# Expert stage of a hybrid decoder step: weights loaded in halves, and the order of its last blocks

## The chip, the cores and the metric

The kernel runs on one core of one Trainium2 chip. TensorE (PE) multiplies; VectorE (DVE) and ScalarE (ACT) work on the results; GpSimd (POOL) issues gathers and scatters by index; SyncE (SP) issues the plain transfers. Sixteen DMA engines move the data, whoever issued the transfer. The metric is device microseconds of one execution, the median of several runs. Rows of the profile come from one further execution, whose times count from its first instruction.

## What is computed

One step of a decoder layer for 512 prompt tokens and 8 sample tokens: a norm, one input projection, two token mixers, their merge with a residual, then a mixture of experts and a final norm. All data are 32-bit floats. The change touches the experts alone:

```python
# x2d: 520 tokens x 1024; a router picks one of 4 groups, then 2 of its 8 experts
for e in range(N_EXPERTS):                                  # 32 experts
    h = jax.nn.silu(x2d @ moe_w_gate[e]) * (x2d @ moe_w_up[e])   # 1024 -> 256
    y = y + combine[:, e:e + 1] * (h @ moe_w_down[e])            # 256 -> 1024
x = x + y;  out = rms_norm(x, norm_final_w)
```

Only the two chosen experts of a token have a weight in `combine` that isn't zero, so each expert needs only its own tokens. Gate, up and down weights of one expert are 1 MiB each, 96 MiB for all.

## The kernel before

The tail phase (`phase_tail`) writes the normed tokens to DRAM, routes them and makes 32 **blocks**, one per expert, of 64 token slots each. Two neighbouring blocks are a **pair** of 128 rows. For a pair, GpSimd gathers the 128 rows from DRAM by an index list (L2299), and TensorE turns them (`turn`, L2476, eight 128x128 transposes) so that the model dimension lies on the partitions; ScalarE and VectorE copy one half each of the turned rows to SBUF (L2618, L2789).

Block k then goes through these steps:

- `gate_up` (L2484): 32 matmuls give gate and up, for 64 slots, in one PSUM buffer of two. It waits for the turned rows, for **both weight matrices of the expert on one semaphore** (`s_gate_up`, 32 counts a load, L2515), and for the product of block k-2.
- silu on ScalarE (L2630), product on VectorE (L2846), `turn_h` on TensorE (L2489), a copy on ScalarE (`hidden`, L2633).
- `down` (L2494): 8 matmuls. It waits for the copy, the down weights and the result of block k-2.
- `result` on VectorE (L2850) copies the output from PSUM to one of two buffers `yo`; it waits until the scatter of block k-2 has landed. GpSimd scatters the buffer to DRAM by index (L2304).

TensorE's written order in iteration k is gate_up(k); at odd k the turn of the next pair; down(k-1); turn_h(k). GpSimd's order for pair p is: wait for turn p, gather pair p+2, scatter blocks 2p-3 and 2p-2. VectorE's order in iteration k is product(k), at odd k its copy of the turned rows, result(k-1).

An expert with more than 64 tokens spills into an **overflow pass**. Its number of passes (at least one) is found early in the stage; each engine loads it into a register (`passes`, L2223 to L2225) after the last block and loops over it. In a pass the block is gate_up, silu, product, turn_h, hidden, down, result and scatter once more, with an expert found at run time; its rows are those of gather 16, turned at block 31, and its weights lie in the buffers SPARE and SPARE_D.

**Weights.** Gate and up have 7 buffers (SLOTS), down has 8 (DOWNS). SyncE issues expert k's gate and up when gate_up(k-7) has ended, then its down weights when down(k-8) has ended (L2253 to L2258). Experts 0 to 6 are loaded before the stage. In SBUF a partition p holds rows 8p to 8p+7 of gate, and of up, 1 KB each, 8 KB in one run. After the last expert come the pass's weights, then (L2266 to L2271) the residual rows and the final gain, 2.5 MiB.

**The end.** After the pass's scatter has landed, SyncE loads the scattered rows (L2273 to L2277) and the tokens' two expert outputs are summed with their weights. For two of the four token tiles TensorE does this with diagonal matrices, which VectorE writes after the last result (L2933). Norm and stores follow.

## Time and profile before

| | |
|---|---|
| median of 3 runs | 1119.31 us (1116.87 to 1123.56) |
| the profiled execution | 1114.2 us, span 1112.5 us |
| mean granted TensorE clock | 0.977 |
| TensorE matmul busy | 1024.0 us, 92% |
| VectorE, ScalarE, GpSimd busy | 566.7, 365.2, 442.1 us |
| HBM read, written | 172.72 MB, 17.55 MB |
| stretch of the expert blocks | about 840 to 1081 us |

Busy time counts instructions at work, by their modelled ends, and not waits on semaphores. The granted clock is a share of 2.4 GHz. The DMA share is the mean busy share of the sixteen engines; it can lie a little over 1. "L2484" is line 2484 of the kernel. In a timeline the brackets at a row's end hold the idle time ahead of it and what ended it; "issue" there means that no engine and no transfer that the profile follows was waited for, and weight loads are among those that it does not follow.

### The profile page before, as it was taken

How to read it: one execution, taken by the hardware profiler on the slowest of the kernel's cores; microseconds unless marked ns; L12 is line 12 of the kernel's file. 1: busy time of each engine (PE TensorE's matmuls, PEld its weight loads, DVE VectorE, ACT ScalarE, POOL GpSimd, SP SyncE). 2: the span in 40 equal slices, each digit the busy share in tenths (PEclk: the TensorE clock that was granted, in tenths of full speed). 3: DMA queues.
4: the chain of work that ended last, by engine and by line, in shares of the span. 5: the costliest groups of instructions: out<-in, count | busy, mean ns of one | idle time of the engine just before them, and what ended most of it. 6: DMA issues, size and time to landing. Idle time of an engine off the chain costs nothing. (4 is left out here: it accounts for less than half of the span.)

```text
span 1112.5 us, 24930 instructions
## 1 busy us (share of the span) xinstructions
PE 1024.0 (92%) x10501; PEld 774.8 (70%) x10501; DVE 566.7 (51%) x1200; ACT 365.2 (33%) x784; POOL 442.1 (40%) x457
## 2 busy tenths in 40 slices
PE   5999999789999999999999999999999999987873
PEld 5777777578888887888888888884575555454441
DVE  6577777555555644777645446333365222111116
ACT  3444544545555443444244450000112111110102
POOL 7646646254554424977653335410001232221110
PEclk9999999899999999999999999999999999988986
DMA  8022221120000007531242224407889999999945
GB/s 258 18 77 72 72 81 38 29 56 4 4 5 4 4 8 197 156 111 35 63 147 82 76 66 161 151 1 290 356 314 351 416 414 415 415 418 415 405 164 226
DMA packets 84792, 182.93 MB, mean 164 GB/s; under 512 B 9824, under 2 KB 59516, under 8 KB 75978
## 3 DMA queue, kind: packets, MB, share of 16 engines
q1 hardware_dynamic: 78173, 168.59, 41.5%
q0 software_dynamic: 5024, 8.36, 2.0%
q10 hardware_dynamic: 1485, 4.39, 1.0%
q8 instruction: 84, 1.38, 0.5%
q14 instruction: 26, 0.21, 0.1%
HBM read 172.72 MB, written 17.55 MB: 171 GB/s over the span
## 5 line engine op out<-in xcount | busy, mean ns | idle before, releaser
L2299 POOL DMA_INDIRECT tl_xn<-d_tok,ex_gidx x16 | 16.9, 1054 | 222.5 <-PE tl_psT L2476 122.3
L2850 DVE COPY tl_xn<-psv 128x512 f32<-128x512 f32 x33 | 22.8, 691 | 81.7 <-DMA d_y<-tl_xn,ex_sidx 62.3
L264 PE MATMUL psv<-xT,w_sum 128*128 128x260 f32 x256 | 61.6, 384 | 1.4 <-DVE uv_gu L1597 0.6
L226 POOL TENSOR_TENSOR w_sum<-w 128x512 f32<-128x512 f32 x16 | 21.2, 1327 | 94.0 <-PE mg_w L264 93.8
L2846 DVE SCALAR_TENSOR_TENSOR ex_sg<-tl_psA,ex_slot_rs,ex_sg 128x128 f32<-128x128 f32 x32 | 11.2, 350 | 92.3 <-ACT ex_sg L2630 92.2
L2630 ACT ACTIVATE ex_sg<-tl_psA,ex_slot_rs 128x128 f32<-128x128 f32 x32 | 11.8, 368 | 134.4 <-PE tl_psA L2484 134.4
L264 PEld LDWEIGHTS psv<-xT,w_sum 128*128 128x128 f32 x256 | 48.4, 190 | 9.9 <-issue 1.0
L1060 PE MATMUL ck_b<-ck_X,ck_V 64*64 64x64 f32 x1280 | 49.7, 222 | 2.6 <-issue 1.6
L264 PE MATMUL rk_ps<-xT,rk_w 128*128 128x260 f32 x208 | 50.2, 384 | 0.0
L2304 POOL DMA_INDIRECT d_y<-tl_xn,ex_sidx x32 | 32.0, 1000 | 42.7 <-PE tl_psT L2476 26.0
L264 PE MATMUL rk_ps<-xS,rk_w 128*128 128x260 f32 x200 | 48.6, 386 | 0.0
L1060 PEld LDWEIGHTS ck_b<-ck_X,ck_V 64*64 64x64 f32 x1280 | 42.9, 134 | 3.9 <-issue 3.7
L1059 PE MATMUL ck_b<-ck_V,ck_X 64*64 64x64 f32 x1024 | 39.7, 221 | 4.7 <-DVE ck_V L1254 3.2
L264 PEld LDWEIGHTS rk_ps<-xT,rk_w 128*128 128x128 f32 x208 | 39.3, 190 | 6.7 <-issue 0.8
L264 PEld LDWEIGHTS rk_ps<-xS,rk_w 128*128 128x128 f32 x200 | 37.4, 190 | 8.0 <-issue 2.5
L1254 DVE TENSOR_TENSOR ck_V<-psv,levels 128x256 f32<-128x256 f32 x40 | 16.8, 421 | 48.7 <-PE psv L1041 48.7
L1059 PEld LDWEIGHTS ck_b<-ck_V,ck_X 64*64 64x64 f32 x1024 | 34.5, 134 | 8.5 <-issue 7.0
L1187 ACT ACTIVATE ck_Z<-ck_b 128x256 f32<-128x256 f32 x64 | 24.5, 382 | 44.3 <-PE ck_b L1059 42.1
L982 POOL TENSOR_TENSOR ck_bk<-br_all,ck_pi 64x512 f32<-64x512 f32 x14 | 17.8, 1272 | 40.3 <-ACT ck_pi L1153 39.8
L264 PE MATMUL uv_psw<-xS,w_uv 128*128 128x260 f32 x128 | 30.7, 383 | 1.2 <-PEq L123 1.2
L264 PE MATMUL psv<-xT,w_uv 128*128 128x260 f32 x128 | 31.3, 387 | 0.0
L264 PE MATMUL psv<-xT,w 128*128 128x260 f32 x128 | 30.9, 384 | 0.0
(627 smaller groups left out, 2814.4 us busy)
## 6 DMA issues: line engine op xcount, KB each, us to landing
wd<-in_moe_w_down SPq DMA_DIRECT2D x13, 1024.0 KB
rk_w<-in_w_in SPq DMA_DIRECT2D x12, 1024.0 KB, 5.5
w_uv<-in_w_in SPq DMA_DIRECT2D x16, 512.0 KB, 5.3
w<-in_w_in SPq DMA_DIRECT2D x8, 1024.0 KB, 5.9
tl_x<-in_moe_w_down SPq DMA_DIRECT2D x8, 1024.0 KB
xT<-in_moe_w_gate SPq DMA_DIRECT2D x5, 1024.0 KB
xT<-in_moe_w_up SPq DMA_DIRECT2D x5, 1024.0 KB
bonus_all<-in_moe_w_gate SPq DMA_DIRECT2D x5, 1024.0 KB
```

The lines of the kernel that those rows point to most:

```text
L226: eng.tensor_tensor(w.t3, w.b22, w.b12, ALU.subtract).then_inc(sem, 1)
L264: ins = eng.matmul(bank[:, 0:TH], w[:, k, :], x[:, k, :], start=(first and k == 0), stop=(last and k == NK // 2 - 1), skip_group_check=True)
L982: eng.tensor_tensor(bk[rows, :, rows], m.br[rows, :, at], pi[rows, :, :], ALU.mult).then_inc(s_bk, 1)
L1059: new_z = eng.matmul(b64(bank[g][2])[own, n, :], X[at, p, :], V[at, p, :], start=True, stop=True)
L1060: new_x = eng.matmul(b64(bank[g][3])[other, n, :], V[at, p, :], X[at, p, :], start=True, stop=True)
L1187: eng.activation(Z[:, grp(g), :], b64(bank[g][2]), ACT.Copy).then_inc(s_z_e[g], 1)
L1254: eng.tensor_tensor(V[:, grp(g), :], b64(bank[g][1]), m.levels[:, lv + 1, :].unsqueeze(1).to_broadcast([P, GP, CH]), ALU.mult)\
L2299: eng.indirect_dma_start(out=xg[:, p % 2, :], out_offset=None, in_=m.d_tok, in_offset=bass.IndirectOffsetOnAxis(ap=gidx[:, p:p + 1], axis= ...
L2304: eng.indirect_dma_start(out=m.d_y2, out_offset=bass.IndirectOffsetOnAxis(ap=rows, axis=0), in_=yo[:, x, :], in_offset=None, bounds_check= ...
L2630: eng.activation(sg[:, out, :], psg[out][:, 0:P], ACT.Silu, scale=scale).then_inc(s_sg, 1)
L2846: eng.scalar_tensor_tensor(out=sg[:, out, :], in0=psg[out][:, P:2 * P], scalar=scale, in1=sg[:, out, :], op0=ALU.mult, op1=ALU.mult).then_ ...
L2850: eng.tensor_copy(yo[:, out, :], psd[out]).then_inc(s_yo, 1)
```

## The change

Gate and up are each loaded in two DMAs of four row groups (rows 0 to 3 and 4 to 7 of a partition's eight) instead of one, and each half of the pair has a semaphore of its own. `gate_up` waits for the first half at its first matmul and for the second at its fifth row group. GpSimd scatters blocks 2p-4 and 2p-3 ahead of the wait for turn p and of gather p+2. The rows of the overflow pass are turned in iteration 30 instead of 31 (`turned_at`). The diagonals are written in iteration 30, behind result 29, and the pass count is loaded into registers at block 16 (for GpSimd after gather 10).

```diff
@@ -2083,15 +2083,22 @@
 
 def load_gate_up(eng, m, a, x, expert):
 
-    for n, src in enumerate((a["moe_w_gate"], a["moe_w_up"])):
-        eng.dma_start(m.wgu[x][:, n], src[0, bass.ds(expert, 1)].rearrange("a (p k) f -> p (a k) f", p=P))\
-           .then_inc(m.s_gate_up[x], 16)
+    for half, sem in enumerate(m.s_gate_up[x]):
+        rows = slice(half * NK // 2, (half + 1) * NK // 2)
+        for n, src in enumerate((a["moe_w_gate"], a["moe_w_up"])):
+            eng.dma_start(m.wgu[x][:, n, rows, :],
+                          src[0, bass.ds(expert, 1)].rearrange("a (p k) f -> p (a k) f", p=P)[:, rows, :]).then_inc(sem, 16)
 
 
...
+
+
+def turned_at(k):
+
+    return NE // 2 if k == NE - 2 else k // 2 + 1 if k % 2 and k < NE - 1 else 0
 
 
 EMPTY = 1 << 14
@@ -2317,17 +2324,19 @@
             gather(2)
             eng.wait_ge(s_list, 2)
             for p in range(1, NE // 2 + 1):
-                eng.wait_ge(s_t, p + 1)
+                if p > 1:
+                    scatter_block(2 * p - 4)
+                    scatter_block(2 * p - 3)
                 if p + 2 <= NE // 2:
+                    eng.wait_ge(s_t, p + 1)
                     if p + 2 == NE // 2:
                         eng.wait_ge(s_list_x, 1)
                     gather(p + 2)
-                if p > 1:
-                    scatter_block(2 * p - 3)
-                scatter_block(2 * p - 2)
+                if p == NE // 4:
+                    n = passes(eng)
+            scatter_block(NE - 2)
             scatter_block(NE - 1)
 
-            n = passes(eng)
             with eng.Fori(0, n) as q:
                 eng.wait_ge(s_now, q * 2 + 1)
                 eng.sem_inc(s_gate, 1)
@@ -2477,9 +2486,11 @@
                                          m.ident[:, :])
                 last.then_inc(s_t, 1)
 
-            def gate_up(x, at, slots_of, out):
+            def gate_up(x, at, slots_of, out, loaded):
                 w = m.wgu[x].rearrange("p n k (h f) -> p k n h f", h=2)
                 for kk in range(NK):
+                    if kk % 4 == 0:
+                        eng.wait_ge(m.s_gate_up[x][kk // 4], loaded)
                     for h, rows in enumerate(halves_of):
                         last = eng.matmul(psg[out][rows, 0:DE].rearrange("s (n f) -> s n f", n=2),
                                           xgT[:, at, kk, slots_of], w[:, kk, :, h, :], start=(kk == 0), stop=(kk == NK - 1))
@@ -2512,18 +2523,19 @@
             eng.wait_ge(s_te2, NT)
             for k in range(NE):
                 eng.wait_ge(s_xgT, 2 * (k // 2) + 2)
-                eng.wait_ge(m.s_gate_up[k % SLOTS], 32 * (k // SLOTS + 1))
                 if k >= 2:
                     eng.wait_ge(s_h, k - 1)
-                gate_up(k % SLOTS, k // 2 % 2, halves_of[k % 2], k % 2)
-                if k % 2:
-                    turn_pair(k // 2 + 1)
+                gate_up(k % SLOTS, k // 2 % 2, halves_of[k % 2], k % 2, 32 * (k // SLOTS + 1))
+                if turned_at(k):
+                    turn_pair(turned_at(k))
                 if k:
                     down_block(k - 1)
                 eng.wait_ge(s_h, k + 1)
                 if k:
                     eng.wait_ge(s_hte, k)
                 turn_h(k % 2)
+                if k == NE // 2:
+                    n = passes(eng)
                 if k == 4:
                     eng.wait_ge(s_over, 1)
                     for j in range(NTT):
@@ -2535,12 +2547,10 @@
                     last.then_inc(s_listed_x, 1)
             down_block(NE - 1)
 
-            n = passes(eng)
             with eng.Fori(0, n) as q:
                 eng.wait_ge(s_xgT, q * 2 + (NE + 2))
-                eng.wait_ge(m.s_gate_up[SPARE], q * 32 + 160)
                 eng.wait_ge(s_h, q + NE)
-                gate_up(SPARE, 0, halves_of[0], 0)
+                gate_up(SPARE, 0, halves_of[0], 0, q * 32 + 160)
                 eng.wait_ge(s_h, q + (NE + 1))
                 eng.wait_ge(s_hte, q + NE)
                 turn_h(0)
@@ -2638,13 +2648,14 @@
                 silu(k % 2, slot_rs[:, k:k + 1])
                 if k == 26:
                     eng.sem_inc(s_gu_free, 1)
-                if k % 2:
-                    eng.wait_ge(s_t, k // 2 + 2)
-                    rows((k // 2 + 1) % 2)
+                if turned_at(k):
+                    eng.wait_ge(s_t, turned_at(k) + 1)
+                    rows(turned_at(k) % 2)
                 eng.wait_ge(s_ht, k + 1)
                 hidden(k % 2)
-
-            n = passes(eng)
+                if k == NE // 2:
+                    n = passes(eng)
+
             with eng.Fori(0, n) as q:
                 eng.wait_ge(s_now, q * 2 + 1)
                 eng.wait_ge(s_gu, q + (NE + 1))
@@ -2912,13 +2923,21 @@
                 do(eng.tensor_scalar(xidx[:, 0:EXTRA], xidx[:, 0:EXTRA], -1 - PITCH, None, ALU.bitwise_and))
                 eng.tensor_copy(gidx[:, NE // 2:NE // 2 + 1], xidx[:, 0:1]).then_inc(s_list_x, 1)
 
+            def diagonals():
+                eng.wait_ge(s_gu, NE - 4)
+                for d, j in enumerate((0, 2)):
+                    for c in range(2):
+                        step.did(eng.tensor_scalar(diag[:, d, c, :], m.ident[:, :], m.weight[:, c, at[j]:at[j] + 1], None, ALU.mult))
+                step.wait()
+                eng.sem_inc(s_diag, 1)
+
             weights()
             for k in range(NE):
                 eng.wait_ge(s_sg, k + 1)
                 product(k % 2, slot_rs[:, k:k + 1])
-                if k % 2:
-                    eng.wait_ge(s_t, k // 2 + 2)
-                    turned((k // 2 + 1) % 2)
+                if turned_at(k):
+                    eng.wait_ge(s_t, turned_at(k) + 1)
+                    turned(turned_at(k) % 2)
                 if k:
                     result_block(k - 1)
                 if k == 0:
@@ -2927,14 +2946,11 @@
                     overflow_lists()
                 if k == 6:
                     extra_indices()
+                if k == NE // 2:
+                    n = passes(eng)
+                if k == NE - 2:
+                    diagonals()
             result_block(NE - 1)
-            for d, j in enumerate((0, 2)):
-                for c in range(2):
-                    step.did(eng.tensor_scalar(diag[:, d, c, :], m.ident[:, :], m.weight[:, c, at[j]:at[j] + 1], None, ALU.mult))
-            step.wait()
-            eng.sem_inc(s_diag, 1)
-
-            n = passes(eng)
             with eng.Fori(0, n) as q:
                 eng.tensor_copy(rs_now[:, :], slot_rs[:, bass.ds(q + NE, 1)])
                 eng.tensor_copy(gidx_now[0:CAP, :], xidx[0:CAP, bass.ds(q + 1, 1)]).then_inc(s_now, 1)
@@ -3026,7 +3042,7 @@
         m.s_wkv = whole.enter_context(nc.semaphore("s_wkv"))
         m.s_rt = whole.enter_context(nc.semaphore("s_rt"))
         m.s_w_out = whole.enter_context(nc.semaphore("s_w_out"))
-        m.s_gate_up = [whole.enter_context(nc.semaphore(f"s_gate_up{x}")) for x in range(SLOTS)]
+        m.s_gate_up = [[whole.enter_context(nc.semaphore(f"s_gate_up{x}{half}")) for half in range(2)] for x in range(SLOTS)]
         m.s_down = [whole.enter_context(nc.semaphore(f"s_down{x}")) for x in range(DOWNS)]
         m.ident, m.below, m.ones = (sb(n, [P, P]) for n in ("ident", "below", "ones"))
         m.vecs = sb("vecs", [P, NVEC])
```

## Rows read from the trace of the kernel before

**Rows 1.** Page: busy line of TensorE, and the packets of the run by size.

```profile
PE 1024.0 (92%) x10501; PEld 774.8 (70%) x10501; DVE 566.7 (51%) x1200; ACT 365.2 (33%) x784; POOL 442.1 (40%) x457
DMA packets 84792, 182.93 MB, mean 164 GB/s; under 512 B 9824, under 2 KB 59516, under 8 KB 75978
```

**Rows 2.** Windows of 20 us: engines' busy time, granted clock, DMA share, GB/s.

```profile
core 0: us, PE busy (x) PEld busy (x) DVE busy (x) ACT busy (x) POOL busy (x), PEclk, DMA share, GB/s
860.00:880.00 20.00, 20.00 (x179) 11.27 (x176) 4.51 (x8) 3.13 (x8) 5.13 (x6) 1.00 1.02 420
1020.00:1040.00 20.00, 15.24 (x97) 7.95 (x93) 2.85 (x6) 2.17 (x6) 3.05 (x3) 0.91 1.02 415
```

**Rows 3.** Waits, 840 to 1112: us in total, times, longest.

```profile
PE tl_psA L2484 <- issue: 17.1, 6, 3.2
```

**Rows 4.** Chain of waits: start us, us, what.

```profile
970.56 2.73 issue
1054.75 2.60 issue
1057.35 5.36 PE tl_psA L2484 x32
```

**Rows 5.** Timeline of TensorE: start, us, instruction group, idle before it.

```profile
1062.64 1.09 PE L2476 MATMUL tl_psT<-ident,tl_xn 128*128 128x128 f32 x8
1063.66 1.94 PE L2494 MATMUL psv<-tl_xnT,ex_hT 128*64 128x512 f32 x8
1065.53 0.33 PE L2489 MATMUL tl_psC<-ident,ex_sg 128*128 128x128 f32 x1
1066.23 1.94 PE L2494 MATMUL psv<-wd_last,ex_hT 128*64 128x512 f32 x8 [0.37 <-ACT ex_hT L2633]
1068.00 3.62 PE L2484 MATMUL tl_psA<-mg,tl_xn 128*64 128x256 f32 x32
1075.44 3.51 PE L2494 MATMUL psv<-wd,ex_hT 128*64 128x512 f32 x8 [0.55 <-ACT ex_hT L2633]
```

**Rows 6.** Windows of 2 and 4 us, columns as in rows 2.

```profile
838.00:840.00 2.00, 0.76 (x24) 0.62 (x22) 1.74 (x8) 1.97 (x4) 0.00 (x0) 1.00 0.69 203
1058.00:1060.00 2.00, 2.00 (x14) 1.39 (x11) 0.00 (x0) 0.00 (x0) 0.00 (x0) 0.54 1.02 408
1070.00:1074.00 4.00, 1.62 (x16) 0.80 (x12) 1.76 (x7) 0.25 (x1) 0.98 (x1) 1.00 0.22 86
```

**Rows 7.** Timeline of SyncE's queue: issues of transfers.

```profile
844.37 0.34 SPq L2087 DMA_DIRECT2D xT<-in_moe_w_gate  x1
1031.36 2.96 SPq L2087 DMA_DIRECT2D w_expert<-in_moe_w_up  x1
```

**Rows 8.** Timeline of GpSimd, VectorE and ScalarE at the stage's end.

```profile
1064.51 0.98 POOL L2304 DMA_INDIRECT d_y<-tl_xn,ex_sidx  x1 [13.10 <-PE tl_psT L2476]
1070.60 0.69 DVE L2850 COPY tl_xn<-psv 128x512 f32<-128x512 f32 x1 [4.26 <-DMA d_y<-tl_xn,ex_sidx]
1071.20 0.87 DVE L2933 TENSOR_SCALAR spare<-ident,weight 128x128 f32<-128x128 f32 x4
1073.35 0.15 DVE L2939 COPY ex_rs_now<-ex_slot_rs 128x1 f32 x1 [1.27 <-issue]
1073.75 0.37 ACT L2630 ACTIVATE ex_sg<-tl_psA,ex_rs_now 128x128 f32<-128x128 f32 x1 [7.58 <-DVE ex_gidx_now L2940]
1080.80 1.00 POOL L2304 DMA_INDIRECT d_y<-tl_xn,ex_sidx_now  x1 [5.29 <-DVE tl_xn L2850]
```

**Rows 9.** Queue q1 in 870:1040, 590:620, 870:872, 1038:1040: packets, MB, share.

```profile
q1 hardware_dynamic: 11353, 63.84, 91.3%
q1 hardware_dynamic: 2062, 2.08, 21.5%
q1 hardware_dynamic: 110, 0.76, 91.0%
q1 hardware_dynamic: 110, 0.59, 71.2%
```

## Prediction

> **What bounds the kernel now.** I read the page's busy line first: TensorE is busy for 92% of the span [rows 1], which says only that the expert stage has to be read by stretches. The windows come next [rows 2]: at 860 to 880 us TensorE is busy for the full 20 us, and at 1020 to 1040 for 15.24 of 20 with a granted clock of 0.91, while the DMA share is 1.02 in both. So from 860 on all 16 DMA engines are full; TensorE lives on the seven experts loaded ahead and then catches up. The waits show where [rows 3]: six times TensorE waits ahead of gate_up with no engine as releaser, 17.1 us in all. The chain gives the first at 970.56 and the last at 1054.75 [rows 4]. They stand ahead of the odd blocks 21 to 31, each behind a long PE turn, and what gate_up waits for there is its weights. After such a wait gate_up takes 5.36 us where a running TensorE takes 3.62 [rows 4, 5], because the granted clock is down to 0.54 in its first part, near the lower of TensorE's two levels, 1.2 GHz [rows 6]. From the end of the first of these waits to that of the last are 1057.35 - 970.56 - 2.73 = 84.06 us for five pairs: 16.8 us a pair, 8.4 an expert.
>
> SyncE's rows [rows 7] show whether earlier issue would help. [...] The weights of block 31 were issued by 1034.32 and used at 1057.35: 23 us of transfers stand ahead of TensorE, so no buffer freed sooner brings a byte sooner. Weights of expert 31 arrive when the DMA engines have worked off everything before them. That arrival and the tail behind it set the end.
>
> The tail, in the timelines [rows 5, 8]: gate_up(31) to 1062.71, turn of the overflow rows 1.09, down(30) at 1063.66, down(31) at 1066.23, gate_up of the overflow pass 1068.00 to 1071.62. Its silu starts only at 1073.75, though: VectorE's copy of block 31's result stood 4.26 us for a scatter that GpSimd issued at 1064.51, after the turn, and then came the diagonals (0.87) and the register load (up to 1.27 ahead of the next copy). From that silu to the pass's scatter at 1080.80 are 7.05 us, with down at 3.51 on a let-down clock.
>
> **The change part by part.**
>
> *Halves, the price.* A 1 MiB gate load is 128 runs of 8 KB: 84792 - 75978 = 8814 packets of 8 KB or more in the run [rows 1], and 33 experts x 2 x 128 make 8448 of them. A half load is 128 runs of 4 KB, so the same bytes go in twice the packets. What does a packet cost beside its bytes? On queue q1 from 870 to 1040 us, 11353 packets with 63.84 MB took 91.3% of 16 x 170 us = 2483 us, 218.7 ns at 5623 B each; in 590 to 620, 2062 packets with 2.08 MB took 103.2 us, 50.0 ns at 1009 B [rows 9]. The line through both has 36.6 ns per KB and 13.1 ns per packet. A least-squares fit over the 85 windows of 2 us between 870 and 1040 (first and last in [rows 9]) gives 37.3 ns per KB and 8.7 ns per packet. I take 8.7, since all its windows are of this stage: 314.5 ns for 8 KB, 161.6 ns for 4 KB. Gate and up of one expert are 256 packets more, and two more DMAs with 16 completions each are 32 more: 288 x 8.7 / 16 = 0.157 us per expert. Experts 7 to 31, which are issued from 844.37 on [rows 7], go through the full engines: 25 x 0.157 = **3.9 us later arrival** of block 31's last weights, 1057.35 + 3.9 = 1061.25. The bounds: 0, if the price overlaps in the engines; 25 x 288 x 13.1 / 16 = 5.9.
>
> *Halves, the gain.* An engine's share of the last half is 16 packets, 2.59 us, so the first half arrives at 1058.66 and is multiplied (3.62 / 2 = 1.81) by 1060.47. The second starts at 1061.25 and ends at 1063.06, against 1062.71 before. The halves thus give back 3.55 (5.36 less 1.81) of what their packets cost; at this point the change is 0.35 us behind. The added wait inside gate_up has LDWEIGHTS and matmuls of the same block queued behind it; it costs TensorE between 0 and the 0.37 us that it sat ahead of down(31) for ScalarE [rows 5] (the nearest row), 33 x 0.37 = 12 at most, of which all but the last two lies in the 17.1 us of waits [rows 3]. I take 0 for those two, at most 0.7.
>
> A page of the Trainium skill speaks against halves: "DMA: Bandwidth & Descriptors" (Anatomy of one DMA, and Bandwidth) has about 2.0 us per DMA beside bytes at 436 GB/s, and the rule to batch to 1 MiB. By that, as an estimate, an expert's three 1 MiB loads would take 13.2 us now, and the two added DMAs 4 us more for each expert, some 100 us in all. The trace disagrees: an expert passes in 8.4 us [rows 4], so the fixed part overlaps in the full queue.
>
> *Turn in block 30.* Its rows are gathered two pairs ahead, as all are. The 1.09 us move from behind block 31's weights to ahead of them, where TensorE waits anyway: block 30's last weights arrive 8.4 before, at 1052.85, and with half a gate_up (1.81), the turn (1.09), down(29) (1.94) and turn_h (0.33) [rows 5] it is done at 1058.0, ahead of 1058.66. Without that cover the turn would cost its 1.09 as now. ScalarE's and VectorE's copies (one each) move along into the same gap. So down(30) starts at 1063.06 instead of 1063.66, **0.6 sooner**, and gate_up of the pass could start 4.34 later as before (1068.00 - 1063.66), at 1067.4. Its weights: down 31 takes 2.59, the first half 2.59, the second 2.59, so they are there at 1066.4 and 1069.0. It ends at 1067.4 + 3.62 = 1071.0.
>
> *Scatters sooner.* Scatter 29 now goes out when its result is copied (1052.85 + 1.81 + 1.09 + 1.94 + 0.69 = 1058.4), and lands by 1064.5 even at the 6.1 us from 1064.51 to the end of VectorE's wait at 1070.60 [rows 8]. The copy of block 31 then waits for down(31) alone: 1066.23 + 1.94 - 0.6 = 1067.6. In the other direction the gathers now stand behind two scatters on GpSimd, each waiting for a result. Result 2p-3 is ahead of product(2p-1) in VectorE's order and so done before turn p; its buffer was scattered a pair earlier, 16.8 us, against 6.1 to land. The gather loses nothing but one or two issues of 1 us; if it lost 6 us it would still have two pairs.
>
> *Diagonals and register loads.* The diagonals run at block 30 in VectorE's idle time; the loads of the pass count run at block 16, at most 1.27 us on TensorE too, at a time when its lead over the weights covers it (2.73 us of wait at 970.56 remain to be shortened). From result to the pass's first copy VectorE took 2.75 (1070.60 to 1073.35) and needs 1.9 without the diagonals: 1069.5, ahead of 1071.0. **Silu at 1071.05 instead of 1073.75: 2.7 sooner.**
>
> *After the silu.* 7.05 us if down runs at 3.51; 5.48 if at 1.94. TensorE then idles for some 1.7 us, with a turn in it, ahead of down. An idle share of 1.24 in 2 us at 838 left the clock at 1.00, and 2.60 us brought it to 0.54 [rows 4, 6]; 1.7 is nearer the first, so I take 5.48: scatter at 1076.5, **4.3 sooner**. The final loads, whose stream ran dry at about 1074 [rows 6], now end at 1077.9, and so the scatter lands beside their rest: between 0 and 1.4 us, I take 0.5. What follows is as before.
>
> The sum: 2.7 + 1.6 - 0.5 = **3.8 us sooner**. Against the profiled execution (1114.2, span 1112.5) that is 1110.4. That execution lies 5.1 below the median of the runs, 1119.31; I take the gain off the median: **1115.5**.
>
> **The rivals.**
>
> *B, packets are free.* The engines overlap the price, block 31's weights arrive at 1057.35 as now. Then gate_up(31) ends at 1059.2, the pass's weights are complete 3 x 2.59 later than block 31's, at 1065.1, its gate_up ends at 1066.9 and the scatter goes out at 1066.95 + 5.48 = 1072.4: 8.4 sooner, less 0.5 as above, 1111.4. For it: the DMA share is above 1, so packets do overlap by 2%. Against: both fits have a price well above zero.
>
> *C, the tail stays on the low clock.* The second half of block 31 and of the pass take half of 5.36 - 3.62 more each, and down 3.51: 0.9 + 0.9 + 1.6 = 3.4 of the 3.8 are gone, 1118.9. For it: today every wait of this stretch ends in a clock of 0.54; against: the waits become less than 1 us each.
>
> *D, the added DMAs hold up the engines (slower).* Should a DMA take engine time of its own at its start or end, the place is the full stretch from 844 to 1057 and there are 50 more of them. At SyncE's 0.34 us for an unhindered issue [rows 7], that is 17.0 us, net 13.2, 1132.5. It turns the sign from 3.8 / 50 = 0.08 us per DMA on. For it: nothing in the rows shows twice as many DMAs in this stretch. Against it: a share of 1.02 leaves no gap between today's three DMAs per 8.4 us. [...]
>
> *E, the halves go in 1 KB runs.* Then the change does not do what it says: 2048 packets x 50.0 ns / 16 = 6.4 us per expert instead of 16 x 314.5 ns = 5.03, and 25 x 1.37 = 34 us later, some 1150. Against it: today's eight rows of 1 KB already go as one packet of 8 KB.
>
> **How the numbers follow.** Forecast 0.50 (its own range 1113 to 1118), B 0.20, C 0.18, D 0.09, E 0.03. The bound of 0.5% is 5.6 us, about what a measurement can tell from none. Faster than that: B, and a fifth of the forecast (the low price of packets): 0.30. Slower: D and E, 0.12. The rest 0.58. The range from 1109 to 1122 takes in B and C with the spread of the runs and leaves out D and E.
>
> **What would show it.** In the changed trace: 4 KB packets and q1's time per MB up by about 2% (0.157 us on the 7.62 of an expert's three loads); gate_up of block 31 in two pieces, its end within a microsecond of 1063; no turn behind it; VectorE's copy of result 31 without a wait on a scatter; silu of the pass some 0.1 us behind its gate_up; a scatter of the pass near 1076.5. The prediction is wrong if the last weights arrive no later than now (B) or over 6 us later (D), or if the tail behind them is not shorter.

## The result, and the profile after

The changed kernel takes **1108.59 us**, median of 20 runs (1105.16 to 1114.16). The kernel before, run beside it, takes 1115.11 us, median of 20 runs (1110.43 to 1123.56). The ratio is 0.9941, with a 95% interval of [0.9924, 0.9959]: 4.6 to 8.5 us sooner on 1115.11. The forecast was 1115.5, no change that can be measured, with a range from 1109.0; the time lies 0.4 us below the range. The profiled execution took 1112.6 us, with a span of 1110.9, which is 4.0 above that median; for that reason the comparison below counts from the start of the stage.

The page of the changed kernel, busy line and packets:

```profile
PE 1020.0 (92%) x10501; PEld 769.2 (69%) x10501; DVE 567.3 (51%) x1200; ACT 365.2 (33%) x784; POOL 441.8 (40%) x457
DMA packets 94296, 182.94 MB, mean 165 GB/s; under 512 B 10880, under 2 KB 60572, under 8 KB 93930
```

Against [rows 1] there are 94296 - 84792 = 9504 packets more, which is exactly 33 experts x 288, and 1056 = 33 x 32 of them are under 512 B, the completions of two more DMAs per expert. The loads do go in 4 KB runs: only 94296 - 93930 = 366 packets of 8 KB or more are left. So rival E is out.

Windows of 20 us of the changed kernel (columns as in [rows 2]), and below them queue q1 from 870 to 1040 us (packets, MB, share):

```profile
860.00:880.00 20.00, 20.00 (x179) 11.45 (x178) 4.18 (x8) 3.13 (x8) 4.82 (x5) 1.00 1.03 410
1020.00:1040.00 20.00, 15.54 (x115) 8.42 (x113) 2.77 (x5) 1.89 (x5) 3.80 (x4) 1.00 1.03 406
```

```profile
DMA packets 20626, 69.22 MB, mean 407 GB/s; under 512 B 3746, under 2 KB 3746, under 8 KB 20615
q1 hardware_dynamic: 16842, 62.50, 92.1%
```

The engines stay full, but they carry less: 410 and 406 GB/s where [rows 2] have 420 and 415, and in 170 us q1 moved 62.50 MB where it moved 63.84 [rows 9], 2.1% less. That is the price of the split, seen as bandwidth. The granted clock in 1020 to 1040 is 1.00, where it was 0.91.

Waits of TensorE in the changed kernel from 840 to 1112 us (total, times, longest):

```profile
PE tl_psA L2495 <- DMA bonus_all<-in_moe_w_up: 4.2, 4, 2.5
PE tl_psA L2495 <- DMA xT<-in_moe_w_up: 4.0, 4, 2.3
PE tl_psA L2495 <- DMA r_all<-in_moe_w_up: 4.0, 4, 2.5
PE tl_psA L2495 <- DMA spare<-in_moe_w_up: 3.9, 4, 2.2
PE tl_psA L2495 <- DMA w_lo<-in_moe_w_up: 3.1, 2, 2.5
...
PE tl_psA L2495 <- DMA w_expert<-in_moe_w_up: 2.3, 4, 0.7
```

[Rows 3] had six waits of up to 3.2 us and no releaser; here are 22 of 21.5 us in all ahead of the 32 blocks (and four short ones, 1.6 us, in the pass), none over 2.5, and each names the load that it waits for. TensorE still waits for weights, in smaller pieces.

The timeline of the changed kernel, first gate_up of the stage and then its end (start us, us, instruction group, idle before it and its releaser):

```profile
842.55 3.67 PE L2495 MATMUL tl_psA<-xT,tl_xn 128*64 128x256 f32 x32
...
1060.99 1.95 PE L2495 MATMUL tl_psA<-w_expert,tl_xn 128*64 128x256 f32 x16 [0.55 <-DMA w_expert<-in_moe_w_up]
1061.69 0.98 POOL L2311 DMA_INDIRECT d_y<-tl_xn,ex_sidx  x1 [6.99 <-DVE tl_xn L2861]
1063.47 1.95 PE L2495 MATMUL tl_psA<-w_expert,tl_xn 128*64 128x256 f32 x16 [0.53 <-DMA w_expert<-in_moe_w_up]
1065.25 1.89 PE L2505 MATMUL psv<-tl_xnT,ex_hT 128*64 128x512 f32 x8
1067.76 1.94 PE L2505 MATMUL psv<-wd_last,ex_hT 128*64 128x512 f32 x8 [0.37 <-ACT ex_hT L2643]
1069.74 0.69 DVE L2861 COPY tl_xn<-psv 128x512 f32<-128x512 f32 x1 [1.87 <-PE psv L2505]
1070.35 0.14 DVE L2955 COPY ex_rs_now<-ex_slot_rs 128x1 f32 x1
1071.71 1.95 PE L2495 MATMUL tl_psA<-mg,tl_xn 128*64 128x256 f32 x16 [0.28 <-DMA mg<-in_moe_w_up]
1073.70 0.37 ACT L2640 ACTIVATE ex_sg<-tl_psA,ex_rs_now 128x128 f32<-128x128 f32 x1 [5.99 <-PE tl_psA L2495]
1075.39 1.94 PE L2505 MATMUL psv<-wd,ex_hT 128*64 128x512 f32 x8 [0.55 <-ACT ex_hT L2643]
1079.17 1.00 POOL L2311 DMA_INDIRECT d_y<-tl_xn,ex_sidx_now  x1 [5.68 <-DVE tl_xn L2861]
```

Read beside [rows 5, 8], step by step. Gate_up(31) comes in two pieces of 1.95, with the second one's weights there at 1063.47. No turn stands behind it. VectorE's copy of result 31 waits for TensorE (1.87) and no longer for a scatter. The register copy follows at once. The silu starts 0.04 behind the pass's gate_up, and down runs in 1.94. That gate_up now waits for its own weights ("mg") and for nothing else. So the serial tail is gone; what is late next is the load.

### The profile page after: what moved, and what is told of

Same layout as the page of the kernel before. It is cut to its first block and busy times, and to the rows that moved or that the text cites. A ratio compares the mean times of both kernels' runs of the same rounds, so it can differ in the third digit from the quotient of the medians.

```text
span 1110.9 us, 24997 instructions
## 1 busy us (share of the span) xinstructions
PE 1020.0 (92%) x10501; PEld 769.2 (69%) x10501; DVE 567.3 (51%) x1200; ACT 365.2 (33%) x784; POOL 441.8 (40%) x457
## 2 busy tenths in 40 slices
DMA packets 94296, 182.94 MB, mean 165 GB/s; under 512 B 10880, under 2 KB 60572, under 8 KB 93930
## 5 line engine op out<-in xcount | busy, mean ns | idle before, releaser
L982 POOL TENSOR_TENSOR ck_bk<-br_all,ck_pi 64x512 f32<-64x512 f32 x14 | 17.8, 1270 | 40.1 <-ACT ck_pi L1153 39.6
```

The costliest lines, as they stand in the source:

```text
L982: eng.tensor_tensor(bk[rows, :, rows], m.br[rows, :, at], pi[rows, :, :], ALU.mult).then_inc(s_bk, 1)
```

## The experiments

All marks below are microseconds from the start of the stage's first gate_up (842.55 in the timeline above) in the one profiled execution of each kernel. "Weights 31" is the start of the last piece of gate_up(31), whose weights come last; "silu" and "scatter" are those of the overflow pass; "end" is the end of the span. Each timed ratio is against the kernel before, in runs on the same chip.

| kernel | stage starts | weights 31 | silu | scatter | end | timed, ratio [95%] |
|---|---|---|---|---|---|---|
| before | 840.66 | 216.69 | 233.09 | 240.14 | 271.84 | |
| before, e12, e13, e14 | 841.06, 838.11, 839.12 | 217.15, 217.68, 215.07 | 233.42, 233.98, 231.09 | 240.50, 241.35, 238.46 | 272.34, 274.09, 271.18 | |
| changed | 842.55 | 220.92 | 231.15 | 236.62 | 268.35 | 0.9941 [0.9924, 0.9959] |
| changed, e9, e15 | 838.46, 846.70 | 221.48, 220.02 | 231.47, 229.98 | 236.93, 235.45 | 268.04, 266.90 | 0.9945 [0.9919, 0.9972] (e9) |
| e1 halves only | 837.91 | 220.74 | 233.78 | 240.60 | 272.09 | 1.0021 [0.9990, 1.0051] |
| e2 tail only | 837.99 | 214.77 | 226.74 | 232.22 | 265.11 | 0.9952 [0.9927, 0.9976] |
| e3, e10 late halves | 837.88, 840.38 | 217.88, 218.32 | 227.83, 228.27 | 233.30, 233.77 | 263.92, 266.92 | 0.9919 [0.9891, 0.9947], 0.9930 [0.9894, 0.9965] |
| e4 halves, one wait | 840.66 | 220.80 | 232.48 | 237.95 | 271.44 | 0.9990 [0.9965, 1.0015] |
| e5 turn only | 843.85 | 218.13 | 229.59 | 235.07 | 268.65 | 0.9952 [0.9927, 0.9977] |
| e6 scatter order only | 837.42 | 218.24 | 230.87 | 236.35 | 268.78 | 0.9985 [0.9944, 1.0026] |
| e7 diagonals, loads only | 838.78 | 217.94 | 232.25 | 237.76 | 271.02 | 0.9972 [0.9934, 1.0010] |
| e8 quarters | 838.91 | 227.26 | 237.54 | 243.01 | 274.79 | 1.0024 [0.9993, 1.0056] |
| e11 late halves, down in 8 KB | 848.83 | 216.06 | 226.06 | 231.53 | 262.57 | 0.9889 [0.9851, 0.9928] |

The theory (A) was the prediction's sum: halves bring the last weights 3.9 us later for their packets and give about as much back, and the shorter tail is the gain. Its main rival (B) was that the packets are free.

### e1: the halves alone

```diff
-                if p > 1:
-                    scatter_block(2 * p - 4)
-                    scatter_block(2 * p - 3)
+                eng.wait_ge(s_t, p + 1)
...
-                if turned_at(k):
-                    turn_pair(turned_at(k))
+                if k % 2:
+                    turn_pair(k // 2 + 1)
...
             result_block(NE - 1)
+            for d, j in enumerate((0, 2)):
...
```

The diff is against the changed kernel: turn, scatters, diagonals and register loads stand as before.

> The kernel before with the halves alone: four half loads and two semaphores for each expert, the wait for the second half at the fifth row group; scatters, turn, diagonals and register loads as before. Theory A (a packet costs 8.7 ns beside its bytes): block 31's last weights come about 4 us later, counted from the first gate_up, its gate_up takes 3.5 us less behind them, and all that follows is as before, with at most 1.6 us from a down on the full clock: ratio to before 0.9985 to 1.0005. Theory B (the halves are worth more in most runs than in the profiled one, because the let-down clock is gone): ratio at or below 0.9975.

1116.46 us against 1113.38 (ratio 1.0021): no gain. The median lies a little above the 0.9985 to 1.0005 of the theory, with an interval that reaches into it, and far from the 0.9975 of the other. The timeline of e1:

```profile
1056.20 1.95 PE L2488 MATMUL tl_psA<-w_expert,tl_xn 128*64 128x256 f32 x16 [2.06 <-DMA w_expert<-in_moe_w_up]
1058.65 1.95 PE L2488 MATMUL tl_psA<-w_expert,tl_xn 128*64 128x256 f32 x16 [0.50 <-DMA w_expert<-in_moe_w_up]
1068.54 0.69 DVE L2852 COPY tl_xn<-psv 128x512 f32<-128x512 f32 x1 [4.31 <-DMA d_y<-tl_xn,ex_sidx]
```

Gate_up(31) ends 1058.65 + 1.95 - 837.91 = 222.69 us into the stage. Before, it ended at 216.69 + 5.36 = 222.05. The halves get back all but 0.6 us of what they cost, and then the copy waits 4.31 us for the scatter as in [rows 8]. Halves alone show no gain.

### e2: the tail alone

```diff
-    for half, sem in enumerate(m.s_gate_up[x]):
...
+    for n, src in enumerate((a["moe_w_gate"], a["moe_w_up"])):
+        eng.dma_start(m.wgu[x][:, n], src[0, bass.ds(expert, 1)].rearrange("a (p k) f -> p (a k) f", p=P))\
+           .then_inc(m.s_gate_up[x], 16)
...
```

Against the changed kernel: whole loads and one wait again; the rest of the change stays.

> The changed kernel with whole loads and one wait for both, as before the change; scatters ahead of the turn wait, turn in block 30, early diagonals and register loads stay. Theory A: block 31's weights come as before and its gate_up takes 5.36 us; the pass's silu starts 3.0 us sooner and its scatter 3.0 to 4.6 us sooner: ratio 0.996 to 0.9975. Theory B (tail is worth less, the halves carry the gain): ratio above 0.9975. A third, that the tail carries all 6.5 us: 0.994.

1108.71 us, ratio 0.9952: the whole gain, within the intervals, without the halves. Queue q1 of e2 from 870 to 1040 us, and its timeline:

```profile
DMA packets 15088, 70.59 MB, mean 415 GB/s; under 512 B 3037, under 2 KB 3037, under 8 KB 9912
q1 hardware_dynamic: 11384, 63.80, 91.4%
```

```profile
1052.76 3.67 PE L2491 MATMUL tl_psA<-w_expert,tl_xn 128*64 128x256 f32 x32 [1.10 <-issue]
1061.02 3.67 PE L2491 MATMUL tl_psA<-mg,tl_xn 128*64 128x256 f32 x32 [0.31 <-DMA mg<-in_moe_w_up]
1064.73 0.37 ACT L2638 ACTIVATE ex_sg<-tl_psA,ex_rs_now 128x128 f32<-128x128 f32 x1 [6.01 <-PE tl_psA L2491]
```

The bandwidth is back at 415 GB/s and q1 at 63.80 MB. The last wait is 1.10 us here, and gate_up(31) takes 3.67, not the 5.36 that was expected; that the moved turn is the reason isn't shown, since e6, which keeps the turn, has 3.67 too. So the prize that the halves were to win, 5.36 less 1.81, has shrunk to 3.67 less 1.95.

### e3 and e10: halves for the last experts only

```diff
+            view = src[0, bass.ds(expert, 1)].rearrange("a (p k) f -> p (a k) f", p=P)
+            if halved:
+                eng.dma_start(m.wgu[x][:, n, rows, :], view[:, rows, :]).then_inc(sem, 16)
+            elif n == half:
+                eng.dma_start(m.wgu[x][:, n], view).then_inc(sem, 16)
...
+FIRST_HALVED = 29
...
```

Against the changed kernel: experts 29 to 31 and the pass come in halves, the others whole.

> The changed kernel with halves for experts 29 to 31 and the pass only; the others are loaded whole. Theory A: the 8 KB packets give back 22 x 0.157 = 3.5 us of the arrival of block 31's last weights, while the early start at the end stays; the pass's scatter comes some 3 us sooner than in the changed kernel: ratio to before 0.990 to 0.992. If packets are free: as the changed kernel, 0.994.

> The changed kernel with halves for experts 29 to 31 and the pass only, once more, beside the changed kernel. Theory A: 3 to 3.5 us sooner than the changed kernel, ratio to before 0.991 to 0.9945. If packets are free: the changed kernel's time.

1104.95 us and 1109.45 us, ratios 0.9919 and 0.9930. The timeline of e3:

```profile
1053.30 1.95 PE L2503 MATMUL tl_psA<-w_expert,tl_xn 128*64 128x256 f32 x16 [1.56 <-DMA w_expert<-in_moe_w_up]
1055.76 1.95 PE L2503 MATMUL tl_psA<-w_expert,tl_xn 128*64 128x256 f32 x16 [0.52 <-DMA w_expert<-in_moe_w_up]
```

The last weights are there at 217.9 and 218.3, some 2.7 us sooner than the 220.8 of the changed kernel, and the pass's silu is 9.95 us behind them, as there. Beside e2 on the same chip it is 1104.95 against 1108.71. Beside the changed kernel on the same chip (e9) it is 1109.45 against 1110.02, 0.6 us where 3 to 3.5 were expected: the mark of the scatter comes 2.6 and 3.0 us sooner than the changed kernel's mean, but a gain in time over the changed kernel is not shown.

### e4: the halves' packets without the halves' waits

```diff
+                for half in range(2):
+                    eng.wait_ge(m.s_gate_up[x][half], loaded)
                 for kk in range(NK):
-                    if kk % 4 == 0:
-                        eng.wait_ge(m.s_gate_up[x][kk // 4], loaded)
```

> The changed kernel, but gate_up waits for both halves ahead of its first matmul: the doubled packets stay, the early start is gone. Theory A: block 31's last weights come 4 us later than before, counted from the first gate_up, its gate_up falls back to about 5.3 us, and the tail's gain is used up: ratio to before 0.999 to 1.001, and 3.5 to 4 us slower than the tail alone. If packets are free: as the tail alone, 0.996 to 0.9975.

1113.45 us, ratio 0.9990. It pays the price and does not collect. Its gate_up(31) runs in 3.67, where 5.3 was expected. The gate_up(31) of e4, and its queue q1 from 870 to 1040 us:

```profile
1061.46 3.67 PE L2495 MATMUL tl_psA<-w_expert,tl_xn 128*64 128x256 f32 x32 [0.80 <-DMA w_expert<-in_moe_w_up]
```

```profile
q1 hardware_dynamic: 16900, 62.66, 92.3%
```

Weights are complete at 1061.46 - 840.66 = 220.80, as in the changed kernel. Against e2, on the same chip, the doubled packets cost 1113.45 - 1108.71 = 4.7 us. Rival B falls here and in e1: over seven traces with whole loads (before, e12 to e14, e2, e6, e7; in e5 no wait shows ahead of gate_up(31)) weights 31 come at 216.8 in the mean (214.8 to 218.2), over five with halves (changed, e9, e15, e1, e4) at 220.8 (220.0 to 221.5). That is **4.0 us later**, where 3.9 was forecast.

### e5, e6, e7: the three moves, one at a time

Each is the kernel before with one move. e5 moves the turn (`turned_at` on TensorE, ScalarE and VectorE), e6 GpSimd's order, e7 diagonals and register loads:

```diff
-                if k % 2:
-                    turn_pair(k // 2 + 1)
+                if turned_at(k):
+                    turn_pair(turned_at(k))
...
```

```diff
-                eng.wait_ge(s_t, p + 1)
+                if p > 1:
+                    scatter_block(2 * p - 4)
+                    scatter_block(2 * p - 3)
                 if p + 2 <= NE // 2:
+                    eng.wait_ge(s_t, p + 1)
...
```

```diff
+                if k == NE // 2:
+                    n = passes(eng)
+                if k == NE - 2:
+                    diagonals()
             result_block(NE - 1)
...
```

> The kernel before with the overflow rows' turn moved to block 30 alone. In the order before, the scatter of block 29 waits for that turn, so moving it also frees the scatter. Theory A: down of block 30 follows gate_up of block 31 at once, VectorE's copy of result 31 has no wait on a scatter, and the pass's silu starts 2.5 to 3 us sooner behind block 31's weights (13.4 us instead of 16.4): ratio 0.995 to 0.998. Theory that the three moves add up (1.1 for the turn, the rest for the others): 15.3 us, 0.999.

> The kernel before with the scatters ahead of the turn wait and gather alone. Theory A: the copy of result 31 stands for down alone, the turn keeps its 1.1 us behind block 31's weights, and the pass's silu starts about 2 us sooner behind them (14.3 us instead of 16.4): ratio 0.996 to 0.999. A theory that the gathers suffer behind the scatters: waits of TensorE ahead of turns, and a time not below before.

> The kernel before with the diagonals at block 30 and the loads of the pass count at block 16 alone; turn and scatters as before, so the copy of result 31 still waits for scatter 29. Theory A: the pass's silu starts 1.5 to 2 us sooner behind block 31's weights (14.6 instead of 16.4), by the 0.87 us of the diagonals and most of the 1.27 us after them: ratio 0.997 to 0.999. If the wait ahead of the copy is all that counts: no gain, 1.000.

1110.45, 1112.34 and 1112.89 us against 1114.89: 0.9952, 0.9985, 0.9972. Only e5's interval leaves out 1. The timelines of e5, e6 and e7, in this order:

```profile
1061.98 3.67 PE L2489 MATMUL tl_psA<-w_expert,tl_xn 128*64 128x256 f32 x32
1069.99 0.69 DVE L2855 COPY tl_xn<-psv 128x512 f32<-128x512 f32 x1 [1.87 <-PE psv L2499]
```

```profile
1055.66 3.67 PE L2485 MATMUL tl_psA<-w_expert,tl_xn 128*64 128x256 f32 x32 [2.31 <-issue]
1068.29 0.37 ACT L2631 ACTIVATE ex_sg<-tl_psA,ex_rs_now 128x128 f32<-128x128 f32 x1 [5.49 <-PE tl_psA L2485]
```

```profile
1056.72 5.36 PE L2485 MATMUL tl_psA<-w_expert,tl_xn 128*64 128x256 f32 x32 [2.60 <-issue]
1069.87 0.69 DVE L2853 COPY tl_xn<-psv 128x512 f32<-128x512 f32 x1 [4.16 <-DMA d_y<-tl_xn,ex_sidx]
```

e5's copy waits for TensorE alone, though the scatters stand in their old order: scatter 29 stood behind the wait for that turn, so to turn sooner is to scatter sooner. e7 keeps the wait for the scatter (4.16) and still gains 1.9: the diagonals had stood behind it. From weights 31 to the silu are 16.25 us before (mean of four traces), 11.46 in e5, 12.63 in e6, 14.31 in e7: gains of 4.8, 3.6 and 1.9, 10.3 together, where all three moves gain 4.3 with whole loads (e2, 11.97) and 6.2 with halves (10.06). So they overlap: they are three ways to shorten one chain, and with all three the pass's gate_up waits for its own weights ("mg" in e2 and in the changed kernel).

e5 and e6 came 1.7 to 1.9 us sooner than expected, since gate_up(31) ran in 3.67 there (a clock that was not let down), which I had not expected without halves. In e5, moreover, no wait stands ahead of gate_up(31), so its weights may have been there earlier, and 11.46 counts from a start that they did not set. From the start of the stage, e5's silu is 3.3 us sooner than before, e6's 2.0 and e7's 0.7.

### e8: quarters

```diff
-    for half, sem in enumerate(m.s_gate_up[x]):
-        rows = slice(half * NK // 2, (half + 1) * NK // 2)
+    for part in range(4):
+        sem = m.s_gate_up[x][part // 2]
+        rows = slice(part * NK // 4, (part + 1) * NK // 4)
...
```

> The changed kernel with gate and up loaded in quarters (runs of 2 KB, eight DMAs for an expert instead of four), two quarters to a semaphore, so that gate_up waits as in the changed kernel. Theory A (price by the packet): 768 data packets and 96 completions more than whole loads, 864 x 8.7 / 16 = 0.47 us for an expert, 11.7 us for 25: block 31's last weights come about 7.8 us later than in the changed kernel, 228.7 us behind the first gate_up, at some 395 GB/s in the full stretch; ratio to before 1.001 to 1.005. If the 4 us of the halves came from their added DMAs at 0.08 us each instead of from packets: four more DMAs, 8 us more, the same; the packet share of queue q1 tells the two apart, since packets of 2 KB would then take half of 161.6 ns, 81, instead of about 85. If the price is not in packets or DMAs: 221 us and the changed kernel's time.

1117.31 us, ratio 1.0024. Queue q1 of e8 from 870 to 1040 us:

```profile
DMA packets 30675, 66.57 MB, mean 392 GB/s; under 512 B 4640, under 2 KB 4640, under 8 KB 30665
q1 hardware_dynamic: 27238, 60.14, 93.9%
```

The last weights come at 227.26, so 10.5 us behind the whole loads' 216.8. By 768 + 6 x 16 = 864 packets more per expert at 8.7 ns they would be 25 x 864 x 8.7 / 16 = 11.7 behind; measured is 7.8 ns a packet here and 4.0 x 16 / (25 x 288) = 8.9 for the halves. The price is near linear in packets, with q1 at 63.8, 62.5 and 60.1 MB in 170 us. Quarters add DMAs in the same proportion to packets as halves do, so the two kernels can't tell a price by the packet from one by the DMA; e11 bears on that.

By the Trainium skill, "DMA: Bandwidth & Descriptors" (Anatomy of one DMA), a DMA that GpSimd issues has a fixed part of about 2.0 us. Taken over to these loads, which SyncE issues, as the prediction took it over, six more DMAs per expert would cost, as an estimate, 12 us more for each. Here they cost 10.5 / 25 = 0.42 us together with their packets, so in this full queue such a part does not add up.

### e11: fewer packets than before

```diff
-    eng.dma_start(m.wd[x][:, :, :], a["moe_w_down"][0, bass.ds(expert, 1)].rearrange("a (k p) c -> p (a k) c", p=P))\
+    eng.dma_start(m.wd[x][:, :, :], a["moe_w_down"][0, bass.ds(expert, 1)].rearrange("a (p k) c -> p (a k) c", p=P))\
...
-                w = m.wgu[x].rearrange("p n k (h f) -> p k n h f", h=2)
+                w = m.wgu[x].rearrange("p n k (f h) -> p k n h f", h=2)
```

Against e3: the down weights are read in runs of 8 KB too, for which gate_up's columns are taken in steps of two.

> The kernel with late halves, and the down weights too in runs of 8 KB: a partition takes two neighbouring rows of down, and gate_up reads its columns with a stride of two so that the hidden dimension comes in that order. Theory A: 128 packets fewer for each down load, 128 x 8.7 / 16 = 0.07 us, 1.7 us for 25: 420 GB/s in the full stretch instead of 414, and 1 to 2 us sooner than late halves alone. A rival: TensorE reads columns at a stride of two more slowly, gate_up takes over 3.7 us, and the time is not below late halves.

1106.25 us against 1116.96, ratio 0.9889 [0.9851, 0.9928], the shortest of all in its ratio; on the same chip the changed kernel took 1110.02 (e9) and late halves alone 1109.45 (e10). Queue q1 of e11 from 870 to 1040 us, and its first gate_up:

```profile
DMA packets 12779, 70.98 MB, mean 418 GB/s; under 512 B 3106, under 2 KB 3106, under 8 KB 5134
q1 hardware_dynamic: 9037, 64.16, 90.9%
```

```profile
848.83 3.84 PE L2503 MATMUL tl_psA<-xT,tl_xn 128*64 128x256 f32 x32
```

Here the packet price is run the other way: 9037 packets instead of 11353, 64.16 MB instead of 63.84, and weights 31 at 216.1 in spite of late halves (217.9 and 218.3 in e3 and e10). The step of two costs gate_up 3.84 instead of 3.67 us, as the rival had it, and the time is shorter even so.

e11 takes packets away and no DMAs, apart from the late halves. By its share of 170 us on 16 engines, q1 spent 38.9 us of engine time per MB before, 38.5 in e11, 40.1 in the changed kernel and 42.5 in e8. From before to e11 that is 9.8 ns for each packet that is gone; from before to the changed kernel and on to e8, where DMAs are added as well, it is 12.9 and 13.0 ns. So, as an estimate from these shares, about three quarters of the halves' price is the packets alone, and up to a quarter may be the added DMAs. Why the arrival shows only 8 to 9 ns of it is open.

### e9, e12 to e15: how far the marks spread

> The changed kernel once more, on the chip of the next two. Theory A, by the stages of the traces so far (25 loads in halves 3.7 us, the tail 7.7 us back): 4 us sooner than before, ratio 0.995 to 0.9975, block 31's last weights 220.8 us behind the first gate_up. If its first measurement was no accident: 0.994 or below.

> The kernel before, for a second trace of it. Theory A (the gain on the path is 3.8 us, and the lowest term of the prediction was its base): first gate_up to end 271 to 273 us, and the start of that stage anywhere from 837 to 849. Theory C (the trace before the change was a lucky one): 273.5 to 275, from later weights of block 31 or a let-down clock in the final sums.

> The kernel before, a third trace: as for the second. Theory A: 271 to 273 us from the first gate_up to the end. Theory C: 273.5 to 275.

> The kernel before, a fourth trace: as for the second. Theory A: 271 to 273 us from the first gate_up to the end. Theory C: 273.5 to 275.

> The changed kernel, a third trace. Theory A and C: 268 to 268.5 us from the first gate_up to the end, as in the two before it; block 31's last weights at 221, the pass's silu 10.0 to 10.3 us behind them.

e9 is the changed kernel on another chip: 1110.02 us, 0.9945, the same gain within the intervals, where 0.995 to 0.9975 or else 0.994 was expected. e12, e13 and e14 are single runs of the kernel before with a profile (1115.13, 1113.97, 1112.02 us), e15 one of the changed kernel (1115.35). One unprofiled run of the kernel before beside them took 1106.77, the shortest of all its runs; single runs say nothing of the gain in time, and only the marks of these four are used. Of the ends, e13's (274.09) and e15's (266.90) fell outside what I expected, so one trace fixes the end only to some 3 us. In the mean of four and three traces the stage takes 272.36 before and 267.76 after, **4.6 us less**. 3.8 of this is there at the pass's scatter (240.11 against 236.33).

## Why the prediction was wrong, by its steps

**What bounds the kernel: right.** The last weights and the serial tail behind them lie on the chain that ends last in the traces before and after; after, it is the pass's own weights that come last ("mg").

**The price of the halves: right in place and size.** 3.9 us forecast, 4.0 measured (e4, e1). Rival B is false. Rival D put a price on 25 x 2 more DMAs beside that of their packets; with 4.0 us in all where the packets alone were to cost 3.9, there is no room for its 17.0, nor for the 3.8 that would have turned the sign. How the 4.0 divide between packets and DMAs is known only roughly (e11). Rival E is false by the packet sizes.

**The gain of the halves: right in sum, for the wrong neighbour.** The second half was to start 1061.25 - 840.66 = 220.59 into the stage and starts at 220.92; gate_up(31) was to end at 222.4 and ends at 222.87. But I compared with a gate_up of 5.36. With the moves in and no early start it is 3.67, in e2 and in e4, behind waits of 1.10 and 0.80, so within the changed kernel the halves give back 1.8 us less than I credited. e2's trace has the scatter at 232.2, 4 us ahead of the changed kernel; its weights were there 2.0 sooner than the mean, so by these marks the halves cost some 2 us. The times don't separate them: 1108.71 and 1108.59.

**Turn, scatters, diagonals: right.** Copy 31 without a scatter's wait, no turn behind gate_up(31), silu 0.04 behind its gate_up. The silu was to be 2.7 us sooner and is 2.0 sooner in the means (232.9 to 230.9): here the gain was smaller than forecast.

**After the silu: right.** 5.48 us to the scatter were forecast, and 5.47 are measured in all three traces of the changed kernel, where the four of before have 7.05 to 7.37: 1.75 sooner, forecast 1.6. Down runs at 1.94, and rival C is false.

**Behind the scatter: not as forecast.** I took 0.5 us more; in the means it is 0.8 less (32.25 to 31.43). Over all kernels of the table this stretch takes 30.6 to 33.6 us, also where nothing of it differs, so neither sign is shown. What changed on the chain there had no term: in the three traces of the changed kernel the first of TensorE's two diagonal sums takes 3.70 us, in the four of before 5.10 to 6.46, and the loads of the scattered rows ahead of it are on the chain for 8.4 to 8.9 us, against 5.6 to 6.0 before. The working of this term was off, too. It has the loads' stream run dry at about 1074; by windows of 1 us before the change, the DMA share is 0.26 at 1070 and 0.08 at 1072, and 0.36 at 1073, where scatter 31 (1072.06) goes out.

**The step that failed** is the base off which the gain was taken: "That execution lies 5.1 below the median of the runs, 1119.31; I take the gain off the median". Three runs stood behind that median. Over 20 runs, these three among them, the kernel before takes 1115.11, and over the 87 later runs taken beside the other kernels 1114.34 (medians). By 20 runs the base was 4.2 us too high, and the profiled execution, 1114.2, was close to the middle. The sum of 3.8 off the profiled execution gave 1110.4, 1.8 from the measured time; off the median it gave 1115.5, 6.9 from it. The rest of the miss, 6.5 - 3.8 = 2.7 us, is the size of the gain. Of that the traces show 0.8: the stage is 4.6 us shorter, with 0.7 less than forecast up to the silu, 0.2 more from there to the scatter and 1.3 more behind it, where the sign isn't shown; that the sum comes so near is in part luck. The other 1.9 us are open: the stage marks give 4.6 and the timed interval begins at 4.6, so it may be nothing but the spread of either. As the chances go, faster by over 0.5% (5.6 us) had 0.30; the gain is 6.5, and its interval holds that bound.

## What to carry to other kernels

Where all DMA engines are full, count packets before you split a load: here a packet, with its share of the added DMAs, delayed the last weights by about 8 to 9 ns of an engine beside its bytes, over every expert, while the early start that a split buys was worth something only at the last loads, where the tail hangs on them. To shorten a tail, first find the one wait that the rest stands behind: one moved turn (e5) freed the scatter and the copy, and took 4.4 us off the time where all four edits together took 6.5 and 6.9. And take a forecast off many runs or off the profiled execution itself, not off the median of three.

## What the runs showed of the hardware that was not expected

The stage starts anywhere between 837.4 and 848.8 us, with the same instructions ahead of it. In the two traces compared here TensorE's granted clock sets that. Timelines of e2 and of e11, some matmul groups of the stage before, and then windows of 2 us of each (columns as in [rows 2]):

```profile
810.10 1.98 PE L2398 MATMUL tl_psC<-rt,tl_xnT 128*128 128x36 f32 x16
811.90 7.11 PE L2356 MATMUL psv<-spare,mg 128*128 128x512 f32 x16
825.47 4.00 PE L2416 MATMUL tl_psA<-ex_hT,tl_xn 128*128 128x128 f32 x32 [0.59 <-DVE ro_picked L2794]
```

```profile
811.50 2.85 PE L2406 MATMUL tl_psC<-rt,tl_xnT 128*128 128x36 f32 x16
814.16 9.62 PE L2364 MATMUL psv<-spare,mg 128*128 128x512 f32 x16
830.25 7.46 PE L2424 MATMUL tl_psA<-ex_hT,tl_xn 128*128 128x128 f32 x32 [0.55 <-DVE ro_picked L2805]
```

```profile
814.00:816.00 2.00, 2.00 (x6) 0.91 (x5) 1.73 (x8) 0.00 (x0) 0.00 (x0) 1.00 1.05 442
832.00:834.00 2.00, 2.00 (x21) 2.00 (x20) 1.50 (x7) 0.00 (x0) 0.00 (x0) 1.00 1.00 412
```

```profile
814.00:816.00 2.00, 2.00 (x4) 0.98 (x5) 1.25 (x8) 0.00 (x0) 0.00 (x0) 0.50 0.98 410
832.00:834.00 2.00, 2.00 (x11) 1.77 (x9) 1.76 (x11) 0.00 (x0) 0.00 (x0) 0.50 1.02 424
```

In e11 the clock is at 0.50, the lower level of 1.2 GHz, in both windows, while the rows show TensorE busy for the whole 2 us. The first fall lies in a group of 16 matmuls of 36 columns that follows without a pause (2.85 us, where e2 has 1.98); ahead of the second lies a pause of 0.55 us. In e2 the same groups, with a pause of 0.59, ran at 1.00. That is 9.62 against 7.11 us and 7.46 against 4.00. With the group of 36 columns these make 6.8 of the 10.8 us between the starts of the stage, 848.83 and 837.99. Why one execution falls and another does not is not settled. It reaches the times: over those 87 runs of the kernel before, the mean granted clock of a run and its time correlate at -0.74; the 26 runs at the lowest clock (mean 0.972) average 1119.5 us and the 33 at the highest (0.980) 1112.8. The three runs behind the base (1116.87 to 1123.56 us) had times at the slower end of this; their clocks are not on record. Nor is the clock the whole of the spread: over the 20 runs of the changed kernel the two correlate at -0.20 only.

A wait of like length does not always let the clock down, either: gate_up(31) took 5.36 us behind a wait of 2.60 in e7 and [rows 4], and 3.67 behind 2.31 in e6. In e6 an earlier block's did so behind a longer wait still:

```profile
1039.86 3.67 PE L2485 MATMUL tl_psA<-bonus_all,tl_xn 128*64 128x256 f32 x32 [3.12 <-issue]
```
